# Shifted copies of a depthwise convolution from SBUF to SBUF, convolution blocks built on the chip, a longer weight ring

**Trace summary.** The page is one execution under the profiler, slowest core; times in us unless marked ns, Lnnn a source line. Parts: engine busy times, 40 slices in busy tenths (PEclk is TensorE's granted clock), DMA queues, the critical chain, the costliest instruction groups (busy, mean ns, idle before and its releaser), DMA issues.

```text
span 1725.4 us, 28843 instructions; the slowest of 8 cores (1676.3 to 1725.4 us)
## 1 busy us (share of the span) xinstructions
PE 1523.1 (88%) x8960; PEld 709.8 (41%) x8960; DVE 825.2 (48%) x1216; ACT 719.2 (42%) x1192; POOL 504.7 (29%) x643
## 2 busy tenths in 40 slices
PE   4677999779997899989999889988999899999998
PEld 2232444224443344444443344434444344444543
DVE  3346646275552654545435454436535454356423
ACT  4325745246552365424533254314533255323521
POOL 1113223052230522314223342315223242225212
PEclk9888999889998999999999999999999999999887
DMA  6997899977999769794558846495566935595352
GB/s 203 282 271 224 276 327 319 286 256 235 326 285 264 252 211 312 214 254 135 171 170 226 216 133 215 155 220 183 159 195 194 252 112 190 153 272 175 117 166 85
DMA packets 185188, 374.84 MB, mean 217 GB/s; under 512 B 20688, under 2 KB 61776, under 8 KB 185040
## 3 DMA queue, kind: packets, MB, share of 16 engines
q1 hardware_dynamic: 184896, 372.87, 72.8%
q0 software_dynamic: 144, 0.13, 0.1%
HBM read 322.20 MB, written 50.86 MB: 216 GB/s over the span
## 4 chain that ended last, share of the span: by engine, by line
PE 53%; DMA 19%; DVE 8%; issue 6%; SPq 6%; POOL 5%; ACT 3%; DVEq 0%; POOLq 0%; ACTq 0%
PE ps_pb L376 21%; DMA usc<-sb_u 13%; PE ps_pb L386 12%; PE ps_pb L758 6%; PE ps_pb L610 5%; DMA sb_stg<-w 5%; PE ps_pb L474 4%; SPq L465 3%; DVE sb_big L703 2%; POOL sb_U L520 2%; DMA sb_wn<-w_b 1%; DVE sb_U L523 1%; SPq L312 1%; POOL sb_sso L695 1%; PE ps_pb L712 1%
## 5 line engine op out<-in xcount | busy, mean ns | idle before, releaser
L376 PE MATMUL ps_pb<-sb_hT,sb_wn 128*128 128x512 bf16 x3072 | 712.0, 386 | 13.4 <-ACT sb_wn L322 9.5
L376 PEld LDWEIGHTS ps_pb<-sb_hT,sb_wn 128*128 128x128 bf16 x3072 | 301.2, 99 | 373.2 <-issue 64.1
L610 PE MATMUL ps_pb<-sb_wn,sb_hT 128*128 128x512 bf16 x1024 | 258.2, 413 | 73.5 <-ACT sb_wn L322 31.2
L386 PE MATMUL ps_pb<-sb_big,sb_wn 128*128 128x512 bf16 x1024 | 244.7, 388 | 0.3 <-DVE sb_wn L319 0.3
L610 PEld LDWEIGHTS ps_pb<-sb_wn,sb_hT 128*128 128x128 bf16 x1024 | 104.3, 104 | 225.4 <-issue 134.7
L322 ACT ACTIVATE sb_wn<-sb_stg 128x1024 bf16<-128x1024 f32 x96 | 100.6, 1049 | 131.7 <-DMA sb_stg<-w 131.6
L489 POOL TENSOR_TENSOR sb_FP<-sb_FP,sb_yb 128x512 f32<-128x512 f32 x56 | 74.1, 1323 | 266.2 <-ACT sb_yb L483 265.4
L386 PEld LDWEIGHTS ps_pb<-sb_big,sb_wn 128*128 128x128 bf16 x1024 | 100.3, 100 | 118.3 <-issue 22.0
L897 POOL TENSOR_TENSOR sb_yb<-sb_FP 128x512 bf16<-128x512 f32 x64 | 82.3, 1287 | 224.5 <-DVE sb_FP L894 224.5
L474 PE MATMUL ps_pb<-sb_big,sb_wn 128*32 128x512 bf16 x2048 | 119.6, 393 | 26.7 <-ACT sb_vT L619 8.5
L319 DVE CAST sb_wn<-sb_stg 128x1024 bf16<-128x1024 f32 x96 | 74.1, 779 | 123.8 <-DMA sb_stg<-w 123.8
(11 more groups left out here) (99 smaller groups left out, 1614.7 us busy)
## 6 DMA issues: line engine op xcount, KB each, us to landing
sb_wn<-w_b SPq DMA_DIRECT2D x576, 256.0 KB, 4.3
sb_stg<-w SPq DMA_DIRECT2D x192, 512.0 KB, 7.8
sb_big<-usc SPq DMA_DIRECT2D x256, 135.0 KB, 6.6
w_b<-sb_wn SPq DMA_DIRECT2D x96, 256.0 KB, 7.3
sb_U<-x SPq DMA_DIRECT2D x36, 512.0 KB, 6.4
out<-sb_U SPq DMA_DIRECT2D x32, 512.0 KB, 7.3
sb_xa<-x SPq DMA_DIRECT2D x28, 512.0 KB, 5.3
usc<-sb_u SPq DMA_DIRECT2D x64, 136.0 KB, 7.8
```

The lines of the kernel that those rows point to most:

```text
L376: S.op("pe", lambda e, bi=bi, kc=kc, wap=wap: e.matmul(pb[bi][:], lhsT=wap[:, kc * 128:(kc + 1) * 128], rhs=hT[:, hbuf, kc, :], start=(kc ...
L386: S.op("pe", lambda e, bi=bi, kc=kc, wap=wap: e.matmul(pb[bi][:], lhsT=wap[:, kc * 128:(kc + 1) * 128], rhs=src[:, kc, :], start=(kc == 0) ...
L610: S.op("pe", lambda e, bi=bi, kc=kc, s=s, wap=wap: e.matmul(pb[bi][:], lhsT=hT[:, hbuf, kc, s * 128:(s + 1) * 128], rhs=wap[:, (kc % 2) * ...
```

**Old kernel.**

| what | value |
|---|---|
| time, median of 3 runs | 1716.28 us (1716.04 to 1730.42) |
| the profiled execution | 1727.07 us, span of the slowest core 1725.4 us |
| spans of the 8 cores | 1676.3 to 1725.4 us |
| PE busy | 1523.1 us, 88% of the span |
| DVE, ACT, POOL busy | 48%, 42%, 29% |
| DMA packets | 185188, 374.84 MB, mean 217 GB/s |
| HBM read, written | 322.20 MB, 50.86 MB |
| chain that ended last, largest shares | PE 53%, DMA 19%, DVE 8% (the store of u to the scratch alone 13%) |

**Computes.**

```python
B, S, D = 16, 2048, 1024                      # float32
h = rms_norm(x, norm_g)
c_val, c_gate, c_z, q, k, v, g_lr, g_r, m_conv, m_gla = split(h @ w_in)
# branch A
u = c_val * sigmoid(c_gate)                   # GLU
u = causal_depthwise_conv(u, conv_w) + conv_b # 31 taps along the positions
u = silu(layer_norm(u, conv_ln_g, conv_ln_b)) * silu(c_z)
y_conv = u @ w_conv_out
# branch B: q, k, v, decay from g_lr; chunked recurrence, RMS norm per head
y_gla = (rms_norm(gla(q, k, v, log_a), gla_norm_g) * silu(g_r)) @ w_gla_out
y = sigmoid(m_conv) * y_conv + sigmoid(m_gla) * y_gla
out = rms_norm(x + y @ w_out, final_g)
```

**Modification.** The shifted copies are made from `u` in SBUF to `u4` in SBUF, by 16 transfers (32 partitions each, 34 KB) per 128 channels instead of one store and four loads. The eight convolution units are no longer loaded: VectorE or GpSimd multiplies a table of taps by a 32x32 identity, in the slot of the ring. From the fourth tile on, when nothing more is staged, the 5 staging buffers become 10 more bf16 slots of the ring (22 in all). Some orders change: the PSUM banks of the convolution, the casts that precede the layer-norm statistics, three of the layer-norm steps, one filler projection.

```diff
+NX = NB + 2 * NS
+W_OF = lambda uid: uid if uid < 24 else uid - 8
+N_W = 88
...
+        m_wide = 3 * N_U
+        stb = stg[:].rearrange("p a t -> p (a t)").bitcast(BF16).rearrange("p (a t) -> p a t", a=2 * NS)
+        def slot_of(m):
+            return m % NB if m < m_wide else (m - m_wide) % NX
+        def slot_ap(i):
+            return wn[:, i, :] if i < NB else stb[:, i - NB, :]
+        def limit(g):
+            return min(g + NB if g + NB < m_wide + NB else max(g + NX, m_wide + NB), n_total)
+        def is_conv(m):
+            return 24 <= m % N_U < 32
         def fresh(m):
             t, k = m // N_U, m % 3
-            return t == 0 or (t == 1 and k != 0) or (t == 2 and k == 2)
+            return not is_conv(m) and (t == 0 or (t == 1 and k != 0) or (t == 2 and k == 2))
...
             if m >= lim:
                 return False
-            slot = m % NB
-            S.op("sp", lambda e: e.dma_start(out=wn[:, slot, :], in_=w_b[m % N_U]),
+            slot = slot_of(m)
+            if m == m_wide + NB:
+                handoff(B["stg"], B["wn"][NB:])
+            if is_conv(m):
+                c = m % N_U - 24
+                S.op("pool" if c % 3 == 2 else "dve", lambda e: e.tensor_tensor(
+                    out=slot_ap(slot).rearrange("p (k o) -> p k o", o=32),
+                    in0=taps[:, c * 32:(c + 1) * 32].unsqueeze(2).to_broadcast([128, 32, 32]),
+                    in1=m32[:].unsqueeze(1).to_broadcast([128, 32, 32]), op=ALU.mult),
+                    reads=[B["taps"], B["m32"]], writes=[B["wn"][slot]])
+                return True
+            S.op("sp", lambda e: e.dma_start(out=slot_ap(slot), in_=w_b[m % N_U]),
                  reads=[B["w_b"][m % N_U]], writes=[B["wn"][slot]], dma_sem=nar_sems[slot])
...
         def advance(g, n):
-            lim = min(g + NB, n_total)
+            lim = limit(g)
...
-                while pos["load"] < min(g + 2 * NB, n_total) and load_one(pos["load"], lim):
+                while pos["load"] < min(g + 2 * NX, n_total) and load_one(pos["load"], lim):
...
-        CBK = [0, 1, 2, 3, 5, 7]
+        CBK = [3, 4, 5, 7, 0, 1]
...
         def glu(t, c):
...
-            S.op("sp", lambda e, ub=ub: e.dma_start(out=usc[ub], in_=u[:, ub, :]),
-                 reads=[B["u"][ub]], writes=[B["usc"][ub]], dma_sem=usc_sems[ub])
         def shift(c):
             ub = c % 4
             for g in range(4):
-                src = bass.AP(usc_t, ub * 128 * 544 + g, [[544, 32], [32 * 544, 4], [1, 540]])
-                S.op("sp", lambda e, c=c, g=g, src=src: e.dma_start(
-                    out=u4[32 * g:32 * g + 32, c, :, 0:540], in_=src),
-                    reads=[B["usc"][ub]], writes=[B["u4"][c][g]], dma_sem=u4_sems[c][g])
+                for bb in range(4):
+                    S.op("sp", lambda e, g=g, bb=bb: e.dma_start(
+                        out=u4[32 * g:32 * g + 32, c, bb, 0:540], in_=u[32 * bb:32 * bb + 32, ub, g:g + 540]),
+                        reads=[B["u"][ub]], writes=[B["u4"][c][g * 4 + bb]], dma_sem=u4_sems[c][g])
...
-        def conv_stat():
-            for i, sl in ((0, S1), (1, S2)):
+        def conv_split(i):
+            for sl in ((S1, S2)[i],):
...
+        def conv_stat():
...
-            set_pbanks([2, 3, 7, 0, 1])
+            set_pbanks([2, 7, 0, 1, 3])
+            conv_split(0)
             for h in range(8):
                 qk(t, h)
+                if h == 0:
+                    conv_split(1)
...
             rbf(t, 0)
-            for c in range(5, 8):
-                ln(c)
-            wide_tm(t, U_GR(0), sgr, B["sgr"], AF.Silu, False)
+            set_pbanks([1, 3, 4, 5, 2, 7, 0])
+            wide_tm(t, U_GR(0), sgr, B["sgr"], AF.Silu, False, lambda s: ln(5 + s) if s < 3 else None)
...
                 if s < 3:
+                    filler()
                     gla_c(t, s)
-                    filler()
```

More of the change, by code:

```diff
@@ L148, in build_nc @@
     x_d = nc.dram_tensor("x", [TOK_CORE, D], F32, kind="ExternalInput").ap()
-    w_f = nc.dram_tensor("w", [N_U, 128, 1024], F32, kind="ExternalInput").ap()
+    w_f = nc.dram_tensor("w", [N_W, 128, 1024], F32, kind="ExternalInput").ap()
     pp_d = nc.dram_tensor("pp", [128, 40], F32, kind="ExternalInput").ap()
@@ L153, in build_nc @@
     fg_d = nc.dram_tensor("fg", [D], F32, kind="ExternalInput").ap()
-    cst_d = nc.dram_tensor("cst", [128, 512], F32, kind="ExternalInput").ap()
+    cst_d = nc.dram_tensor("cst", [128, 1024], F32, kind="ExternalInput").ap()
     out_d = nc.dram_tensor("out", [TOK_CORE, D], F32, kind="ExternalOutput").ap()
     w_b = nc.dram_tensor("w_b", [N_U, 128, 1024], BF16, kind="Internal").ap()
-    usc_t = nc.dram_tensor("usc", [4, 128, 544], BF16, kind="Internal")
-    usc = usc_t.ap()
     S = Sched()
@@ L210, in build_nc @@
         FP = sb("FP", [128, 10, 512], F32)
-        cst = FP[:, 0, :]
+        cst = FP[:, 0:2, :].rearrange("p a t -> p (a t)")
+        taps = sb("taps", [128, 256], BF16)
+        m32 = sb("m32", [128, 32], BF16)
         HP = sb("HP", [128, 4, 512], BF16)
@@ L232, in build_nc @@
         mk("halo", 8); mk("ssx", 16); mk("sso", 4); mk("Tst", 4)
-        mk("wn", NB); mk("xa", 2); mk("hb", 2); mk("hT", 2); mk("u", 4)
+        mk("wn", NX); mk("xa", 2); mk("hb", 2); mk("hT", 2); mk("u", 4)
         mk("U1", 8); mk("aconv", 8); mk("sgr", 4); mk("vT", 4); mk("agla", 4); mk("yb", 8)
@@ L239, in build_nc @@
         B["Rbf"] = [[Buf("Rbf%d_%d" % (i, h)) for h in range(4)] for i in range(2)]
-        B["u4"] = [[Buf("u4_%d_%d" % (i, g)) for g in range(4)] for i in range(8)]
-        mk("usc", 4)
+        B["u4"] = [[Buf("u4_%d_%d" % (i, g)) for g in range(16)] for i in range(8)]
         PB = B["pb"]
@@ L257, in build_nc @@
         B["cst"] = B["FP"][0]
+        mk("taps"); mk("m32")
         def x0_load(s):
@@ L264, in build_nc @@
         x0_load(0)
-        S.op("sp", lambda e: e.dma_start(out=cst, in_=cst_d), writes=[B["cst"]], dma_sem=newsem("c_cst"))
+        S.op("sp", lambda e: e.dma_start(out=cst, in_=cst_d), writes=[B["FP"][0], B["FP"][1]], dma_sem=newsem("c_cst"))
         S.op("sp", lambda e: e.dma_start(out=pp[:], in_=pp_d), writes=[B["pp"]], dma_sem=newsem("c_pp"))
@@ L275, in build_nc @@
         S.op("dve", lambda e: e.tensor_copy(out=wglr[:], in_=cst[:, 256:512]), reads=[B["cst"]], writes=[B["wglr"]])
+        S.op("dve", lambda e: e.tensor_copy(out=taps[:], in_=cst[:, 512:768]), reads=[B["FP"][1]], writes=[B["taps"]])
+        S.op("dve", lambda e: e.tensor_copy(out=m32[:], in_=cst[:, 768:800]), reads=[B["FP"][1]], writes=[B["m32"]])
         S.op("dve", lambda e: e.tensor_scalar(out=pp[:, 32:36], in0=pp[:, 32:36], scalar1=-1.0, scalar2=0.0,
@@ L282, in build_nc @@
         S.op("dve", lambda e: e.memset(onesb[:], 1.0), writes=[B["onesb"]])
-        nar_sems = [newsem("wn%d" % i) for i in range(NB)]
+        nar_sems = [newsem("wn%d" % i) for i in range(NX)]
         stg_sems = [newsem("sg%d" % i) for i in range(NS)]
@@ L305, in load_one @@
                 staged[m] = i
-                S.op("sp", lambda e: e.dma_start(out=stg[:, i, :], in_=w_f[m % N_U]),
+                S.op("sp", lambda e: e.dma_start(out=stg[:, i, :], in_=w_f[W_OF(m % N_U)]),
                      writes=[B["stg"][i]], dma_sem=stg_sems[i])
@@ L356, in units @@
             assert pos["cast"] >= g + n
-            return [(wn[:, (g + i) % NB, :], B["wn"][(g + i) % NB]) for i in range(n)]
+            return [(slot_ap(slot_of(g + i)), B["wn"][slot_of(g + i)]) for i in range(n)]
         def unit(t, uid):
@@ L435, in build_nc @@
         u4_sems = [[newsem("u4s_%d_%d" % (i, g)) for g in range(4)] for i in range(8)]
-        usc_sems = [newsem("usc%d" % i) for i in range(4)]
         MU, RS = 8, 9
@@ L600, in decay_exp, with wide_tm @@
                  reads=[B["gar"]], writes=[B["gar"]])
-        def wide_tm(t, uid, dst, dstb, func, split):
+        def wide_tm(t, uid, dst, dstb, func, split, extra=None):
             hbuf = t % 2
@@ L621, in wide_tm @@
                         reads=[PB[bi]], writes=[dstb[s]])
+                if extra is not None:
+                    extra(s)
         def qk(t, h):
@@ L964, in _unit, with _pack_weights @@
     return blk.reshape(8, 128, width).transpose(1, 0, 2).reshape(128, 8 * width)
-def _pack_weights(w_in, conv_w, w_conv_out, w_gla_out, w_out):
-    w = np.zeros((N_U, 128, 1024), np.float32)
+def _pack_weights(w_in, w_conv_out, w_gla_out, w_out):
+    w = np.zeros((N_W, 128, 1024), np.float32)
     o_cval, o_cgate, o_cz, o_q, o_k, o_v, o_glr, o_gr, o_mc, o_mg = 0, 1024, 2048, 3072, 3584, 4096, 5120, 5136, 6160, 7184
     for c in range(8):
[L970 to L976, removed]
+        w[W_OF(U_CG(c))] = _unit(w_in, o_cgate + c * 128, 128, 128)
+        w[W_OF(U_CV(c))] = _unit(w_in, o_cval + c * 128, 128, 128)
+        w[W_OF(U_CZ(c))] = _unit(w_in, o_cz + c * 128, 128, 128)
+        w[W_OF(U_MC(c))] = _unit(w_in, o_mc + c * 128, 128, 128)
+        w[W_OF(U_MG(c))] = _unit(w_in, o_mg + c * 128, 128, 128)
```

(18 more changed lines are left out.)

**After the run.** Run time went up by 12.9%.

The changed kernel takes 1943.62 us (median of 4 runs) beside 1719.32 us for the kernel before: a ratio of 1.1286, 95% interval 1.1218 to 1.1355. It is 224 us slower, on average 28 us for each of the eight tiles. The profiled execution took 1944.55 us, with a span of 1943.0 us. (Some executions ran at a lower clock on one die or both and took longer; the ratios here leave them out.)

A forecast was written before the change was run, and what follows sets the result against it. It took the PE to wait for shifted copies through DRAM, with DMA engines 96% busy from GLU to convolution end. 12 + 8 + 24 + 28 = 72 us off 1716 gave about 1644; predicted 1645 us, range 1575 to 1740.

The forecast's parts named there:

- The step that failed: GLU to convolution end: 32-row copies issue faster than 0.435 us, just fitting the needed 0.33 us, with 28 of 35 us won.
- The slower case: Copy issues before the last convolution block: 140 at 0.435 us are 61 us, about 1752 us in all; slower had chance 0.22.
- full DMA engines: Old shifted copies: four issues take 1.74 us at the least, and 2.61 us when the DMA engines are full.
- the PE waiting for the shifted copies: GLU to convolution end: PE waits through u's DRAM store, 7.78 us in one link; at most about 5 us a tile winnable.
- The other gains: Outside the GLU-to-convolution stretch: 12 us in the first tile, 8 in the next two, 24 in the rest of the tiles.
- the new orders and the longer ring: Rest of a tile, idling 8 us in 138.00: they win 3 us of that, 24 us in all.
- The stretch: GLU to convolution end, 61.00 us with PE busy 56.23: 28 of some 35 us won over eight tiles.
- Staging: First three tiles: eight 0.5 MB loads less, about 17 us; taken as 12 us in the first, 8 us in the next two.

**Why the prediction was wrong.**

**The main cause.** Each SBUF to SBUF copy costs 0.59 us of its queue's time, 0.63 from start to start, at each of the three sizes tried (8.5, 33.8 and 135 KB). 128 of them are 81 us in a stretch that has 56 us of matmuls (a tile's GLU, v and convolution), and the convolution needs the last of them. With the copies alone put back to the DRAM route (40 issues a tile) the kernel took 1612.73 us instead of 1943.62; with the copies dealt over two queues 1677.39; with three quarters of each row left out of the copies 1945.1; with a quarter of their number at the same bytes (read from the normalized input in place of u) 1603.16.

**The step that failed: "a copy of 32 rows instead of 128 should issue faster than 0.435, and I take it as just fitting".** The prediction counted some 140 issues before the last convolution block, 54 us into the stretch, and needed about 0.33 us an issue. (54 us over 140 issues are 0.39; 0.33 holds if the first issue comes some 7 us into the stretch, which it did not say. It came at 6.3 us.) So it set the limit rightly, and then took a price that follows the size. The trace of before had shown otherwise, in loads of a 512 KB input, a 256 KB constant and a 20 KB table (start us, us, engine line operation, tiles, number):

```profile
1.07 0.39 SPq L260 DMA_DIRECT2D sb_U<-x  x1
1.51 0.42 SPq L265 DMA_DIRECT2D sb_FP<-cst  x1
1.98 0.42 SPq L266 DMA_DIRECT2D sb_pp<-pp  x1
```

The runs showed 591, 591 and 592 ns for 8.5, 33.8 and 135 KB between two places in SBUF. The row of issues therefore ends 94 us into the stretch and not 54 us: the first copy is issued at 6.3 us, then come 87.9 us on the queue.

**The slower case named the right mechanism and was far too small.** This case, an issue that costs the same whatever its size, got 0.435 us an issue, the least that the DRAM reads of before had cost, and came to 1752 us. Its price was that of another kind of transfer: reads from DRAM have a median of 429 ns, copies inside SBUF 591. (The prediction also put the 2.61 us that four such reads once took down to full DMA engines. The trace of before does not bear that out: four took 2.95 us at 727.88 us while the engines moved 226 GB/s, and four 1.74 us at 751.80 us while they moved 258.) The case also left out two things that a late queue sets off. The four buffers of u come free only when their copies are read, so the stall reaches back into GLU and v: the PE waited 6.41 us for one u there and 3.96 us for another. And the clock fell with the idle time: in the stretch, of which the PE idled 32.8 us, the granted clock was 0.80 of 2.4 GHz, where 1.2 GHz is the lower level, and the same matmuls took 66.7 us against 55.5 in the kernel with the DRAM route back. Of the 43.2 us by which these two kernels' stretches differ (99.50 and 56.30), 32.0 are idle time and 11.2 longer matmuls at the lower clock.

The Trainium skill, Perfetto Trace Analysis, section What "DMA-bound" means, lists the issuing sequencer as a bound of its own, seen as a track solid with DMA slices. The trace agrees: copies fill 82.3 of 87.9 us of SP's queue while the DMA engines are busy 37% of the stretch. The same section says that large descriptors are what matters; here the number of transfers mattered, and a quarter of the bytes in each row changed nothing (1945.1 us).

The Trainium skill, DMA: Bandwidth & Descriptors, section Issuing engines are not separate DMA queues, says that issuing from several engines only saves the sequencer's time, usually small beside the DMA. Here that time was what bound: 0.59 us in series beside a landing of 1.9 us that overlaps, and a second queue saved 266 us.

**The PE did not wait for the shifted copies; the store of u held back the weights.** The prediction read the DRAM round trip, 7.78 us in one link of the chain of waits, as the PE waiting for the shifted copies, and allowed 5 us a tile for its removal (4.77 us over eight tiles are 38 us, not the 35 it gave). The PE's rows of the kernel before show what ended its idle time in the fifth tile:

```profile
944.28 8.75 PE L610 MATMUL ps_pb<-sb_wn,sb_hT 128*128 128x512 bf16 x32 [4.16 <-DMA sb_wn<-w_b]
954.39 5.77 PE L610 MATMUL ps_pb<-sb_wn,sb_hT 128*128 128x512 bf16 x26 [1.36 <-DMA sb_wn<-w_b]
...
967.17 7.31 PE L474 MATMUL ps_pb<-sb_big,sb_wn 128*32 128x512 bf16 x132 [1.32 <-DMA sb_wn<-w_b]
```

These are weight loads, queued behind the stores and reads of u. SP, which issues all of them in order, waited 11.7 us in this stretch for stores of u to land, and the chain of waits goes from such a store to a weight load and to the PE (start us, us, what):

```profile
954.34 5.70 DMA usc<-sb_u
...
961.88 5.16 DMA sb_wn<-w_b
967.17 7.31 PE ps_pb L474 x132
```

So the store was on the path, but the copies were not what was missing, and the store did not have to go. (No run takes the store alone out of the kernel before.) With the round trip put back and the rest of the change kept (eight loads fewer a tile, a ring of 22 slots, the new orders), SP still waited 5.6 us for it, no weight load held the PE in this stretch, and the stretch fell from 66.00 to 56.30 us. With the store gone and four large copies in its place it was 57.90 us, no shorter. Which part of the rest does most was not tried.

**The other gains were right in kind and set too low.** The prediction gave the new orders and the longer ring 3 us in the rest of a tile; in the fifth tile that part won 8.0 us (133.50 to 125.50), where 1.2 us of idle PE is left, and 7.3 us with the DRAM route back. The stretch won 9.7 us there, against 3.5 us a tile forecast. Staging was forecast at 20 us in the first three tiles and was not measured by itself; the kernel with the DRAM route back writes the first u of the fourth tile 20.4 us earlier than the kernel before (697.74 and 718.14 us, on the slowest core of each), and this holds all gains of those tiles but the direct copies. In all the prediction gave 72 us; with the copies put back the kernel was 6.1% faster than before, about 105 us.

**What to carry to other kernels.**

Count the DMA issues that must be done between a producer and its consumer, multiply by the queue's time from start to start for that kind of transfer, and compare with the stretch; the bytes of a copy made no difference to this here. Sixteen transfers of 34 KB took 10.02 us of the queue where four of 135 KB took 2.50, so a detour through DRAM with few large transfers can be better than the direct way with many small ones. A chain of waits through a DMA does not yet say that its data is what is missing: look at what the busy engine's own rows name as the end of its idle time. Here it was weight loads behind that DMA in the queue, and the wait went away with the DMA still in place.

**What the runs showed of the hardware that was not expected.**

- The issue of a copy inside SBUF has the same median for 8.5, 33.8 and 135 KB: 591, 591 and 592 ns. Reads of 135 KB from DRAM to the same places have 429 ns, and the stores of u from SBUF to DRAM (136 KB) had 320 ns in the kernel before, so a source in SBUF does not make the difference by itself. What does was not tried.
- Two queues issue such copies side by side with little loss: medians of 598 ns on SP and 614 ns on ACT, against 591 on SP alone.
- The small copies land quickly: 1.9 us from issue for 34 KB and 1.8 us for 8.5 KB (medians). Copies of 135 KB inside SBUF took 6.0 us, and reads of 135 KB from DRAM 5.1 us in the kernel with the DRAM route back, so it is not the way inside SBUF alone that makes a landing quick (the DMA engines were busier there too, 87% and 86% of the stretch against 37%). Quick landing was of no use with the queue as the limit.
